# Loading the second group's late tile twice, and reordering the down additions of the first group

## The edit

Tile 3 is loaded twice. The first copy goes into `XC`, a float32 view of `ATY[:, 8:24]` (activations of the first group), issued when the last P3 of the first group's down projection is done; tile 3's squares and its scaled input `HT` are made from it, and `w_out` of the second group waits for this copy. The second load goes into `X[0]`, now issued after tile 2's last U product; the residual additions of tile 3 wait for it. In the first group's down projection the additions of P1, P3 and P5 and the weight differences between them stand in another order, and the sums for the final norm and its scaling move later. The second group's VectorE and ScalarE orders in the mixing part are those of the later groups.

```diff
--- before.py
+++ after.py
@@ -196,6 +196,7 @@
         VH = N1[:, 0:4 * MT].rearrange("p (t j) -> p t j", t=4)
         Z = [N1[:, 4 * MT + 2 * (MT + 2) * i:4 * MT + 2 * (MT + 2) * (i + 1)].bitcast(F32) for i in range(2)]
         SN = N1[:, 0:8 * MT].rearrange("p (k t) -> p k t", k=8)
+        XC = ATY[:, 8:24, :].bitcast(F32).rearrange("p (k h) t -> p k (h t)", h=2)
         WSF4 = ATY[:, 16:20, :].bitcast(F32)
         WSF = [WSF4[:, 2 * i:2 * i + 2, :].rearrange("p c (h i) -> p (c h) i", h=2) for i in range(2)]
         VS = [HT[:, 0, :, hf * HM:(hf + 1) * HM] for hf in range(2)]
@@ -211,6 +212,7 @@
         s_x = [[sem(f"x_landed{i}_{j}") for j in range(4)] for i in range(3)]
         s_st = [[sem(f"x_stored{i}_{j}") for j in range(4)] for i in range(3)]
         s_tst = [sem(f"tail_stored{i}") for i in range(2)]
+        s_xc = [sem(f"copy_landed{j}") for j in range(4)]
         s_wvl = [sem(f"wv_landed{j}") for j in range(4)]
         s_wv = sem("wv_cast")
         s_un = [sem(f"unit_landed{i}") for i in range(UNITS)]
@@ -708,7 +710,7 @@
                 down_fast(g, 0, behind, {("P7", 0): lambda: stat("fn", a - 1)} if g > 0 else {})
                 behind = up_fast(g, 2, None)
                 behind = up_fast(g, 3, behind)
-                stats = {("P7", 2): lambda: stat("fn", a)}
+                stats = {("P7", 3 if g == 0 else 2): lambda: stat("fn", a)}
                 if not last:
                     stats["P6", 0] = lambda: stat("n1", a + 2)
                     stats["P6", 3] = lambda: stat_le(a + 2)
@@ -1189,7 +1191,25 @@
                 add_x(("P5", "d", g, i, 1), b, 5)
                 add_x(("P2", "d", g, i, 3), a, 3)
                 add_x(("P1", "d", g, i, 0), a, 0)
-                for pair in ((0, 1), (2, 3)):
+                if g == 0:
+                    add_x(("P3", "d", g, i, 0), a, 4)
+                    add_x(("P3", "d", g, i, 1), a, 5)
+                    step(work, next(ns))
+                    step(made, 1)
+                    add_x(("P5", "d", g, i, 2), b, 6)
+                    add_x(("P1", "d", g, i, 1), a, 1)
+                    add_x(("P5", "d", g, i, 3), b, 7)
+                    step(work, next(ns))
+                    step(made, 1)
+                    add_x(("P3", "d", g, i, 2), a, 6)
+                    add_x(("P1", "d", g, i, 2), a, 2)
+                    step(work, next(ns))
+                    step(made, 1)
+                    add_x(("P3", "d", g, i, 3), a, 7)
+                    step(work, next(ns))
+                    add_x(("P1", "d", g, i, 3), a, 3)
+                    step(made, 1)
+                for pair in ((0, 1), (2, 3)) if g > 0 else ():
                     for j in pair:
                         if j > 1:
                             add_x(("P5", "d", g, i, j), b, 4 + j)
@@ -1334,9 +1354,9 @@
                     v_variance_sums(a, 1)
                     v_variance(a, 1)
                     v_bias(a, 1)
-                    conv(a, lambda c: step(work, ((0, 0, 0, 0, 1, 2) if g == 1 else (0, 0, 2, 1, 1, 1))[c]))
+                    conv(a, lambda c: step(work, (0, 0, 2, 1, 1, 1)[c]))
                     for c in range(4):
-                        su(a, c, work, ((2, 3, 3, 2) if g == 1 else (1, 2, 2, 2))[c])
+                        su(a, c, work, (1, 2, 2, 2)[c])
                     step(ln_eps(b))
                     y_root(a, "a")
                     v_variance_sums(b, 0)
@@ -1382,6 +1402,8 @@
                 work = itertools.chain(adds("n2", a), adds("n2", b))
                 step(work, 7)
                 for dc in range(8):
+                    if g == 1:
+                        q.wait_ge(s_x[b % 3][dc // 2], x_value(b))
                     add_x(("out", b, dc), b, dc)
                     step(work, (0, 1, 0, 1, 0, 1, 2, 2)[dc])
                 norms = ht_norm(b)
@@ -1406,7 +1428,7 @@
                 if g > 0:
                     ns = (0, 0) + (1, 1, 1, 1, 0, 0, 0, 0) + (0, 0, 0, 0) + (0, 0, 1, 1) + (2, 2, 2, 0)
                 else:
-                    ns = (0, 0) + (0,) * 8 + (0,) * 4 + (0, 0, 0, 0) + (1, 1, 1, 1)
+                    ns = (0, 0) + (0,) * 4 + (0,) * 4 + (0, 0, 0, 0) + (1, 1, 1, 1)
                 down_fast(g, 0, behind, made, work, ns)
                 step(work, 8)
                 made = sum_weights("u", 3) if g == 0 else iter(())
@@ -1414,13 +1436,14 @@
                 n1 = adds("n1", a + 2) if not last else iter(())
                 ahead = sum_weights("d", 1) if g == 0 else iter(())
                 work = itertools.chain(made, act_sum3(g, 1), n1)
-                behind = up_fast(g, 3, behind, work, (1, 0, 0, 1, 1, 1, 1, 1) if g == 0 else (0, 0, 0, 1, 1, 1, 1, 1))
+                behind = up_fast(g, 3, behind, work, (1, 0, 1, 1, 1, 1, 1, 1) if g == 0 else (0, 0, 0, 1, 1, 1, 1, 1))
                 fn = adds("fn", a)
                 if not last:
-                    ns = (0, 0) + (1, 0, 1, 0, 1, 1, 1, 1) + (1,) if g == 0 else (1, 1) + (1, 0, 1, 0, 0, 1, 1, 1) + (0,)
-                    ns += (1, 1, 1) + (2, 0, 0, 1) + (2, 2, 2, 1)
+                    ns = (1, 1) + (1, 1, 1, 0) + (1,) if g == 0 else (1, 1) + (1, 0, 1, 0, 0, 1, 1, 1) + (0,)
+                    ns += (1, 1, 1) + ((2, 0, 0, 0) + (0, 2, 2, 2) if g == 0 else (2, 0, 0, 1) + (2, 2, 2, 1))
                     work = itertools.chain(n1, itertools.islice(fn, 6), ln_eps(a + 2), fn, final_scale(a))
                     down_fast(g, 1, behind, ahead, work, ns)
+                    step(work, 8)
                 else:
                     down_fast(g, 1, behind, iter(()), fn, (0, 0) + (0, 0, 0, 0, 0, 1, 1, 1) + (0, 1, 1, 1))
             b = NMT - 1
@@ -1498,6 +1521,8 @@
                                lambda c: read_before(("B" if which == "a" else "U", m, c)))
 
             def x_landed(m):
+                if m == 3:
+                    return lambda c: q.wait_ge(s_xc[c // 2], 16)
                 return lambda c: q.wait_ge(s_x[m % 3][c // 2], x_value(m))
 
             def n1_root(m):
@@ -1537,12 +1562,14 @@
                 e.activation(out=r[:, :], in_=r[:, :], func=AF.Exp, scale=-0.5).then_inc(s_rsf, 1)
 
             def gain(m, k):
-                e.activation(out=HT[:, m % 2, k, :], in_=X[m % 3][:, k, :], func=AF.Identity,
+                src = XC if m == 3 else X[m % 3]
+                e.activation(out=HT[:, m % 2, k, :], in_=src[:, k, :], func=AF.Identity,
                              scale=pcol(G1, k)).then_inc(s_hta[m % 2], 1)
 
             def gains1(m):
+                landed_ = x_landed(m)
                 for k in range(8):
-                    q.wait_ge(s_x[m % 3][k // 2], x_value(m))
+                    landed_(k)
                     landed(("P4", "u", m // 2 - 1, 3, 3))
                     gain(m, k)
                     yield
@@ -1764,7 +1791,7 @@
                 last = g == NGRP - 1
                 if g > 0:
                     w1 = gains1(b)
-                    w2 = squares("n1", b, X[b % 3], x_landed(b))
+                    w2 = squares("n1", b, XC if g == 1 else X[b % 3], x_landed(b))
                     v_sums(a, 0)
                     v_sums(a, 1)
                     v_sums(a, 2)
@@ -1778,21 +1805,14 @@
                     v_done()
                     tap(a, 0)
                     tap(a, 1)
-                    if g == 1:
-                        tap(a, 2)
-                        tap(a, 3)
-                        step(w2, 3)
-                        step(w1, 8)
-                        step(w2, 5)
-                    else:
-                        step(w2, 2)
-                        step(w1, 2)
-                        tap(a, 2)
-                        step(w2, 3)
-                        step(w1, 2)
-                        tap(a, 3)
-                        step(w2, 3)
-                        step(w1, 4)
+                    step(w2, 2)
+                    step(w1, 2)
+                    tap(a, 2)
+                    step(w2, 3)
+                    step(w1, 2)
+                    tap(a, 3)
+                    step(w2, 3)
+                    step(w1, 4)
                     ya, yb = y_squares(a, "a"), y_squares(a, "b")
                     step(ya, 4)
                     n1_root(b)
@@ -1859,7 +1879,7 @@
                     fn_root(a - 1)
                 behind = up_fast(g, 2, None, (), (0, 0, 0, 0))
                 n1 = squares("n1", a + 2, X[(a + 2) % 3], x_landed(a + 2)) if not last else iter(())
-                behind = up_fast(g, 3, behind, n1, (1, 1, 1, 1))
+                behind = up_fast(g, 3, behind, n1, (1, 2, 0, 2) if g == 0 else (1, 1, 1, 1))
                 up_a12(*behind)
                 up_a21(*behind)
                 fn = squares("fn", a, X[a % 3],
@@ -1872,6 +1892,8 @@
                     step(w1, 4)
                     step(fn, 1)
                     step(w1, 2)
+                    if g == 0:
+                        step(fn, 1)
                     n1_root(a + 2)
                     step(fn, 4)
                 else:
@@ -1958,7 +1980,7 @@
```

(10 more changed lines are left out.)

## The computation

```python
def reference(x, ...):                      # x: (4, 8192, 1024) float32, one layer
    h = rmsnorm(x, norm1_g)
    p = h @ w_in                            # 1024 -> 2560, cut into B, C, x~, u, v of 512
    y_a = B * causal_depthwise_conv(C * x~, conv_w)        # width 3
    v = layernorm(v, gmlp_ln_g, gmlp_ln_b)
    y_b = u * spatial_gating(v, gmlp_ws, gmlp_bs)          # 128x128 per head, chunk-causal mask
    y = concat([rmsnorm(y_a, out_norm_conv_g), rmsnorm(y_b, out_norm_gmlp_g)])
    x = x + y @ w_out                       # 1024 -> 1024
    h2 = rmsnorm(x, norm2_g)
    a = relu(h2 @ w_up)                     # 1024 -> 4096
    x = x + (a * a) @ w_down                # 4096 -> 1024
    return rmsnorm(x, final_g)
```

## Baseline

| what | value |
|---|---|
| median of the runs | 1269.42 us |
| profiled execution, its own time | 1267.88 us |
| its span on the slowest core | 1266.3 us |
| TensorE matmuls (PE) busy | 1222.3 us, 97% |
| VectorE (DVE) busy | 927.8 us, 73% |
| ScalarE (ACT) busy | 599.1 us, 47% |
| PE waits for VectorE's residual additions (L993) | 9.4 us, 6 waits, longest 3.4 us |

### Its profile

One profiled execution on the slowest core, in us unless ns is written; L12 is line 12 of the kernel. 1 busy time (PEld: TensorE's weight loads), 2 busy tenths in 40 slices (PEclk: granted clock), 3 DMA queues, 4 the chain that ended last, 5 costly groups with the idle time before them and its releaser, 6 DMA issues.

```text
span 1266.3 us, 20355 instructions; the slowest of 8 cores (1259.2 to 1266.3 us)
## 1 busy us (share of the span) xinstructions
PE 1222.3 (97%) x5986; PEld 564.7 (45%) x6103; DVE 927.8 (73%) x1504; ACT 599.1 (47%) x1079; POOL 133.1 (11%) x249
## 2 busy tenths in 40 slices
PE   8999999998989999999999999999999999999997
PEld 5443443443434444444444444444444444444445
DVE  4688967678667996666758987665776899666667
ACT  5334560272456556137446466406545745712623
POOL 2010010010000101112110100111110010111110
PEclk9999999999999999999999999999999999999999
DMA  9964275995971735787892543669788172378543
GB/s 227 151 115 71 52 163 160 199 203 159 168 180 35 133 67 104 212 217 156 184 181 96 88 115 70 181 155 236 203 132 204 34 133 68 83 200 200 117 134 134
DMA packets 58697, 181.05 MB, mean 143 GB/s; under 512 B 5728, under 2 KB 16096, under 8 KB 58592
## 3 DMA queue, kind: packets, MB, share of 16 engines
q0 software_dynamic: 42448, 128.47, 52.1%
q1 hardware_dynamic: 15568, 49.19, 11.7%
q10 hardware_dynamic: 576, 2.10, 0.6%
HBM read 232.68 MB, written 31.46 MB: 209 GB/s over the span
## 4 chain that ended last, share of the span: by engine, by line
PE 76%; DVE 10%; issue 6%; ACT 4%; DMA 3%; SPq 0%; DVEq 0%; POOL 0%; ACTq 0%; POOLq 0%
PE PS L512 49%; PE PS L363 17%; PE PS L498 4%; DVE X L993 3%; DVE SACC L796 2%; PE PS L408 2%; ACT SQF L1493 2%; DMA RING<-wcb 1%; DMA X<-xT 1%; PE PS L739 1%; DVE HT L1025 1%; DVE ATY L812 1%; DVE RL L1013 1%; PE PS L452 1%; ACT HT L1540 0%
## 5 line engine op out<-in xcount | busy, mean ns | idle before, releaser
L512 PE MATMUL PS<-ATY,RING 128*128 128x512 bf16 x1475 | 333.2, 382 | 11.0 <-DVE X L993 9.4
L993 DVE TENSOR_TENSOR X<-PS,X 128x512 f32<-128x512 f32 x280 | 187.1, 687 | 86.4 <-PE PS L512 79.7
L512 PEld LDWEIGHTS PS<-ATY,RING 128*128 128x128 bf16 x1504 | 147.4, 98 | 190.0 <-issue 16.9
L363 PE MATMUL PS<-HT,RING 128*128 128x512 bf16 x998 | 227.3, 379 | 3.5 <-DMA RING<-wcb 1.1
L512 PE MATMUL PS<-YS,RING 128*128 128x512 bf16 x752 | 181.4, 379 | 0.8
L1493 ACT ACTIVATE SQF<-X 128x512 f32<-128x512 f32 x150 | 92.2, 624 | 142.2 <-DVE SACC L796 97.1
L363 PEld LDWEIGHTS PS<-HT,RING 128*128 128x128 bf16 x1024 | 97.2, 98 | 117.7 <-issue 3.3
L512 PE MATMUL PS<-HT,RING 128*128 128x512 bf16 x565 | 140.2, 379 | 0.6
L1083 DVE TENSOR_TENSOR RL<-PS,MS 128x512 f32<-128x512 f32 x96 | 66.3, 691 | 98.7 <-PE PS L512 98.7
L796 DVE TENSOR_TENSOR SACC<-SACC,SQF 128x512 f32<-128x512 f32 x154 | 105.6, 686 | 18.9 <-ACT SQF L1493 16.0
L512 PEld LDWEIGHTS PS<-YS,RING 128*128 128x128 bf16 x768 | 74.8, 98 | 91.0 <-issue 1.9
(11 more groups left out here) (154 smaller groups left out, 1385.6 us busy)
## 6 DMA issues: line engine op xcount, KB each, us to landing
RING<-tsum POOLq DMA_DIRECT2D x84, 512.0 KB, 9.2
RING<-w_up POOLq DMA_DIRECT2D x55, 512.0 KB, 9.5
RING<-w_down POOLq DMA_DIRECT2D x52, 512.0 KB, 9.6
X<-xT SPq DMA_DIRECT2D x32, 512.0 KB, 11.4
tsum<-RING SPq DMA_DIRECT2D x28, 512.0 KB, 4.7
oT<-X SPq DMA_DIRECT2D x28, 512.0 KB, 10.9
RING<-wcb POOLq DMA_DIRECT2D x16, 512.0 KB, 13.3
RING<-w_out POOLq DMA_DIRECT2D x16, 512.0 KB, 13.5
```

The costliest lines, as they stand in the source:

```text
L363: ins = e.matmul(ps, lhsT=weight(g, name, k, lo), rhs=rhs(k), start=k == 0, stop=k == kn - 1)
L512: ins = e.matmul(ps[:, :], lhsT=weight(g, (mat, kind, i), k, 128 * j), rhs=rhs(k), start=bank is None and k == 0, stop=k == kn - 1, skip_g ...
L993: e.tensor_tensor(out=X[m % 3][:, dc, :], in0=ps[:, :], in1=X[m % 3][:, dc, :], op=ALU.add).then_inc(done, 1)
```

## A guess before measuring

The prediction took TensorE to bound the kernel, busy almost throughout. Its terms gave 1269.4 - 6 (first group) - 5 (second group) + 1 (copy's traffic) = 1259.4 us, with a range of 1254.5 to 1266 us.

## Timing with the edit

Run time stayed within half a per cent, up by 0.45%.

The changed kernel takes 1276.13 us (median of 4 runs, 1274.32 to 1277.73) where the kernel before takes 1269.51 us beside it; the ratio is 1.0045, with a 95% interval of 1.0032 to 1.0058. The profiled execution took 1274.32 us, with a span of 1272.7 us on its slowest core, core 5; the mean span of its 8 cores is 1267.8 us, where the kernel before has 1263.3 us (slowest 1266.3 us).

A forecast was written before the change was run, and what follows sets the result against it.

The forecast's parts named there:

- The first group's new order: First group's down projections: additions ahead of some weight differences shorten TensorE's two waits (4 us) and raise the clock (2 us).
- The earlier squares of tile 3: Second group's mixing part: the early copy brings the stretch near the third group's length, winning 5 of 6.1 us.
- I count 1 us for that: Near 319 us: the 2 MB copy beside the second group's C and B weight loads costs 1 us.
- The strongest way to the other side: Second group's C and B weights held up 8 us or more, low clock, new first-group waits: about 1272 us; chance 0.05.

## Review

### Why the prediction was wrong

The prediction was 1259.4 us, 10 us faster, from three terms: 6 us won in the first group, 5 us won in the second, 1 us lost to the copy's traffic. The kernel took 1276.1 us. Two terms held, the third was far off, and two costs that the sum did not have came beside it.

**The first group's new order.** The claim was that adding P3's and P5's results ahead of some of the weight differences would shorten TensorE's two waits (2.8 and 3.4 us) and their slow matmuls, worth 6 us. It held: the stretch from the first group's block products to the second group's V went from 178.9 to 172.0 us (means of the 8 cores), 6.9 us less. With the new order and no copy it was 6.1 us less. On the slowest core one of the two waits is gone and 1.8 us of the other are left.

**The earlier squares of tile 3.** The claim was 5 of the 6.1 us by which the second group was longer than the third. It held: with only the double load and the second group's new order, that stretch grew by just 0.5 us although TensorE waited 5.7 us for weights in it, so it won 5.2 us. In the changed kernel the wait of 2.6 us for tile 3's squares is gone, and so is the one for the convolution that stood in front of it:

```profile
376.45 0.41 PE L452 MATMUL PS<-WST,N 128*64 128x128 bf16 x8 [2.02 <-DVE YS L929]
```

**The step that failed: "I count 1 us for that".** The copy of tile 3 goes out near the loads of the second group's weights; the prediction saw that the C and B weights took 18.7 us to land and were only some 2 us ahead of their use, and still priced the delay at 1 us, without a reason. The copy alone cost TensorE 5.5 to 7.1 us of waits for these weights. The sum also put at nothing what the new order does to the same loads, and that tile 0's store now lies across them. In all, the stretch from the second group's V to the third group's went from 309.5 to 320.8 us; with the 5.2 us that were won in it, the loss is 16.5 us where the sum had 1. Of these, 14.5 us are TensorE's wait for the C and B weights (before: none). The other 2.0 us are slower matmuls: on the slowest core 20 matmuls took 24.3 us, 16.0 us of it waits, where 25 took 5.4 us before. The two stretches together grew by 4.4 us and the mean span of the cores by 4.5 us; the slowest core's span grew by 6.4 us, as the cores lie further apart (1261.7 to 1272.7 us, before 1259.2 to 1266.3 us).

**The main cause, shown.** The second group's C and B weights land after TensorE wants them, because two transfers of 2.1 MB share the DMA engines with them and because their lead has shrunk. The same change with the copy and tile 0's store held back until these weights had landed took 1260.5 us, ratio 0.9938, with 4.1 us of the wait left. So most of the loss is in what lies across these loads, and the two wins are real. It has three parts:

- The copy, 2.1 MB, at the same moment as the weights. With only the store held the wait was 9.6 us, with both held 4.1 us: 5.5 us for the copy; with the store in its place it is 7.1 us (14.5 against 7.4). With the double load and no new order in the first group the wait was 5.7 us.
- Tile 0's store, another 2.1 MB. It was there before, but the last of the four units of C and B weights then landed 4.2 us after V had begun, before its use, and now 12.6 us after even with both held. With only the copy held the wait was 7.4 us, 3.3 us above both held. The new order without any copy had 8.8 us; there tile 3's ordinary load, which follows the store, reached these weights as well.
- The new order itself, 4.1 us that stay with both held. It brings TensorE to V 7 us sooner, but GpSimd issues the V, x and C/B loads in this order, and both V loads now wait until VectorE has made weight differences, which the new order puts later: the second V load went out 26.6 us ahead of V before and 15.4 us ahead after (means of the cores). Of these 11.2 us, 6.9 are TensorE's earlier arrival, the rest is the later issue. The last C/B load went out hardly later against V (13.3 and 12.2 us ahead), but it stands behind the others in one queue. The prediction did not see that a faster TensorE eats its own lead over the loads.

The parts sum to 4.1 + 5.5 + 3.3 = 12.9 us of the 14.5 us measured; where all three meet there is 1.6 us more. Holding back the loads of the output projection's weights (`w_out`), which the copy also brings forward, left 14.4 us: they are no part of it.

**The new order alone is a loss**, which the prediction would have called a gain of 6 us: with it and no copy the kernel took 1273.5 us, ratio 1.0039. It won 6.1 us in the first group and lost 11.7 us in the next stretch: 8.8 us are the wait for the C and B weights, and its matmuls took 3.4 us longer (305.3 against 301.9 us, the stretch without its waits); its other waits were 0.5 us shorter. The prediction took each win as if the loads behind it stood still.

**The strongest way to the other side** was named rightly: the copy holds the C and B weights up by 8 us or more and TensorE runs on at the low clock, about 1272 us. It was given a chance of 0.05, although the numbers then at hand (DMA engines full, 2 us of lead, and 6 us by which TensorE would come sooner) spoke for a much larger one: the whole lead was smaller than the win that was forecast for the stretch in front of it. Its last part, new waits from the additions moved later in the first group, did not come: that stretch became shorter.

**Where the slowness of a load comes from.** In the changed kernel the four units of C and B weights landed 4.2, 4.8 and 5.3 us apart (by when TensorE went on: 347.03, 351.26, 356.05, 361.34) with the copy or the store in flight; with both held the last three landed 3.0 to 3.1 us apart (on core 4), and with the store held 2.9 to 3.1 us apart as the copy ended. The Trainium skill, in "DMA: Bandwidth & Descriptors", section "Queues, rings and completion order", says that each DMA engine takes turns, packet by packet, between the queues that have work for it. The spacings agree with that: with only the copy held, the store went out 11 us after the last of the four C and B loads, and still these landed 4.4 us apart (means of the cores).

What is still open: why the waits are 1.6 us longer than the parts' sum. No order was tried in which the weight differences end sooner, so it is not shown that this would win the 4.1 us that are left.

### What to carry to other kernels

Before a stretch is shortened, look at the loads that the next stretch starts with: at what releases them, and at how far ahead of their use they land. Here a win of 6 to 7 us ahead of loads with 2 us of lead, which were released 4 us later and not sooner, turned into a wait. An early copy was not free beside loads that were on time by 2 us: issued some 28 us later, behind the weights, and with the store behind it, it turned a loss of 0.45% into a win of 0.6%; with the copy alone moved the win was 0.2%.

### What was not expected of the hardware

- A transfer's price depends on who is beside it. The input loads of 512 KB took 6.9 us (median) to land at 347 us in the kernel before, and 19.2 us when they were issued with the weights at 320 us; a store of 2.1 MB cost TensorE 3.3 us of waits for its weights and a load of 2.1 MB 5.5 us, each alone, and 4.9 and 7.1 us beside the other.
- Short waits can cost more than their length. From the kernel with both transfers held to the whole change the wait grew by 10.4 us (4.1 to 14.5) and the stretch by 12.4 us (308.4 to 320.8). Without its waits the stretch took 301.9 us before and with both held (waits of 4.1 us), 303.9 us with the whole change and 305.3 us with the new order alone, so the extra does not follow the length of the waits. On core 5 of the whole change, between the waits and behind them TensorE ran at a granted clock of 0.59 and 0.54, close to its lower level of 1.2 GHz, after long idle times with two matmuls between them.
